# Three-branch mixer: filler in single column tiles behind each chain step, decays first, both softmax tiles in step, constant products in the norm sites

**Trace summary.** The page is one execution under the profiler, slowest core; times in us unless marked ns, Lnnn a source line. Parts: engine busy times, 40 slices in busy tenths (PEclk is TensorE's granted clock), DMA queues, the critical chain, the costliest instruction groups (busy, mean ns, idle before and its releaser), DMA issues.

```text
span 2418.1 us, 36974 instructions
## 1 busy us (share of the span) xinstructions
PE 2228.4 (92%) x15006; PEld 2040.6 (84%) x15006; DVE 1519.8 (63%) x1998; ACT 1156.6 (48%) x1494; POOL 11.0 (0%) x24
## 2 busy tenths in 40 slices
PE   2988989999897989999999989999999899989998
PEld 1977988997786888998998879986998889869986
DVE  6755658775765648775555777546654776467545
ACT  2453535554444544654443575444544654445443
POOL 0000000000000000000000000000000000000000
PEclk9998989999998889999999999999999989899998
DMA  7754634775563445565555445552655322135560
GB/s 279 259 180 138 204 107 165 245 232 192 212 229 137 167 139 192 168 194 187 193 185 172 157 148 189 184 190 88 237 186 175 122 93 71 36 105 205 184 190 36
DMA packets 109912, 409.28 MB, mean 169 GB/s; under 512 B 12304, under 2 KB 12304, under 8 KB 108208
## 3 DMA queue, kind: packets, MB, share of 16 engines
q1 hardware_dynamic: 107568, 392.22, 48.3%
q0 software_dynamic: 2176, 14.71, 1.7%
HBM read 405.83 MB, written 1.05 MB: 168 GB/s over the span
## 4 chain that ended last, share of the span: by engine, by line
PE 79%; DVE 12%; ACT 5%; issue 3%; DMA 1%; DVEq 0%; SPq 0%; ACTq 0%
PE psum L611 16%; PE psum L612 16%; PE psum L613 16%; PE psum L684 6%; PE psum L685 6%; PE psum L686 6%; ACT work L1229 2%; DVE cut_lo L1804 2%; DVE work L1761 2%; DVE work L1772 2%; PE psum L1027 1%; DVE work L1768 1%; ACT cut_hi L1238 1%; PE psum L656 1%; PE psum L658 1%
## 5 line engine op out<-in xcount | busy, mean ns | idle before, releaser
L1804 DVE TENSOR_TENSOR cut_lo<-raw,cut_hi 128x1024 fp32r<-128x1024 f32 x649 | 779.9, 1222 | 463.0 <-ACT cut_hi L1238 461.7
L611 PE MATMUL psum<-h_hi,cut_hi 128*128 128x256 f32 x3328 | 971.5, 292 | 47.8 <-DVE cut_lo L1804 42.0
L612 PE MATMUL psum<-h_lo,cut_hi 128*128 128x256 f32 x3328 | 961.3, 289 | 0.0
L613 PE MATMUL psum<-h_hi,cut_lo 128*128 128x256 f32 x3328 | 960.0, 288 | 0.0
L1238 ACT ACTIVATE cut_hi<-raw 128x1024 fp32r<-128x1024 f32 x649 | 664.8, 1053 | 460.5 <-PE psum L613 242.6
L611 PEld LDWEIGHTS psum<-h_hi,cut_hi 128*128 128x128 f32 x3328 | 658.2, 198 | 62.2 <-issue 50.5
L612 PEld LDWEIGHTS psum<-h_lo,cut_hi 128*128 128x128 f32 x3328 | 658.2, 198 | 1.4 <-issue 1.4
L613 PEld LDWEIGHTS psum<-h_hi,cut_lo 128*128 128x128 f32 x3328 | 657.0, 197 | 0.0
L684 PE MATMUL psum<-cut_hi,g_hi 128*128 128x512 f32 x656 | 259.6, 396 | 5.1 <-DVE cut_lo L1804 2.9
L685 PE MATMUL psum<-cut_lo,g_hi 128*128 128x512 f32 x656 | 258.3, 394 | 0.0
L686 PE MATMUL psum<-cut_hi,g_lo 128*128 128x512 f32 x656 | 258.1, 393 | 0.0
(11 more groups left out here) (167 smaller groups left out, 1857.0 us busy)
## 6 DMA issues: line engine op xcount, KB each, us to landing
raw<-in_stream SPq DMA_DIRECT2D x745, 512.0 KB, 4.3
work<-in_ln_rows POOLq DMA_DIRECT2D x6, 1024.0 KB, 5.3
work<-in_tab POOLq DMA_DIRECT2D x2, 1664.0 KB, 7.2
work<-in_tabc POOLq DMA_DIRECT2D x1, 1088.0 KB, 5.4
x_tok<-in_x POOLq DMA_DIRECT2D x1, 1024.0 KB, 10.0
work<-in_taba POOLq DMA_DIRECT2D x1, 1024.0 KB, 4.9
out<-x_tok SPq DMA_DIRECT2D x1, 1024.0 KB, 3.9
work<-in_c_row SPq DMA_DIRECT2D x1, 512.0 KB, 3.9
```

The source lines that it names most:

```text
L611: pe.matmul(out, hi, pair[0][:, k, :], start=first, stop=False)
L612: pe.matmul(out, hi, pair[1][:, k, :], start=False, stop=False)
L613: third = pe.matmul(out, lo, pair[0][:, k, :], start=False, stop=last)
L1804: dve.tensor_tensor(cut_lo[slot_of[n]], raw[s % RAW_SLOTS][:, :, :], cut_hi[slot_of[n]].bitcast(F32), ALU.subtract).then_inc(*LO(n))
```

**Starting point.**

- time, median of 3 runs: 2418.24 us (2417.82 to 2419.23)
- profiled execution's own time: 2420.21 us
- its span in the profile: 2418.1 us
- granted TensorE clock, mean of the execution: 0.949
- TensorE busy: 2228.4 us (92%)
- VectorE busy: 1519.8 us (63%)
- ScalarE busy: 1156.6 us (48%)
- chain that ended last, by engine: PE 79%, DVE 12%, ACT 5%
- bytes read from HBM, mean rate: 405.83 MB, 168 GB/s

**Computes.**

```python
h = modulate(rms_norm(x, norm1_g), shift1, scale1)
(rq, rk, rv, rg, gq, gk, gv, glr, gg, fq, fk, fv, ff) = jnp.split(h @ w_in, split_points, axis=-1)
ret = retention(heads(rq, RET_DK), heads(rk, RET_DK), heads(rv, RET_DV))
ret = head_group_norm(ret, ret_norm_g.reshape(N_HEADS, RET_DV)).reshape(b, s, BRANCH_W)
ret = jax.nn.silu(rg) * ret
log_a = jax.nn.log_sigmoid((glr @ w_gla_a2 + b_gla_a).astype(F32)) / GLA_TAU
gla_o = gla(heads(gq, GLA_DK), heads(gk, GLA_DK), heads(gv, GLA_DV), heads(log_a, GLA_DK))
gla_o = jax.nn.silu(gg) * rms_norm(gla_o, gla_norm_g).reshape(b, s, BRANCH_W)
fox_o = forgetting_attention(rms_norm(heads(fq, FOX_D), q_norm_g),
                             rms_norm(heads(fk, FOX_D), k_norm_g),
                             heads(fv, FOX_D), ff + b_fox_f).reshape(b, s, BRANCH_W)
y_br = jnp.einsum('bsnw,nwd->bsnd', jnp.stack([ret, gla_o, fox_o], axis=2), w_br)
gates = jax.nn.sigmoid(h @ w_mg + b_mg).reshape(b, s, N_BRANCH, D_MODEL)
mixed = jnp.sum(gates * y_br, axis=2) @ w_o
x = x + gate1[:, None, :] * mixed
```

**Change tried.** One driver, `drive_one`, gives the order of the mixer for all three engines. The filler now yields after each column tile (or half a token product), the gates (`mg`) are part of the same filler, and the fixed batches of filler between the branches become short. Filler and chain products take PSUM banks from separate pools (three and five banks). The log-sigmoids and running sums of both the `gla` and the `fox` branch (`decays`) run ahead of retention, with a tile of their own for the result. In `fox` the norms of q and k go together, and the two query tiles of the softmax run side by side, each with its own buffers; the exponent takes the negated maximum as its bias and sums its rows itself, one head at a time. In most of the norm sites TensorE multiplies constants (`keep_busy`) into a bank that is rewritten later.

```diff
+def drive_one(decays, retention, gla, fox, filler, finished):
+
+    until(filler, finished, "rk0")
+    weave(decays, filler, finished)
+    until(filler, finished, "rk2")
+    weave(retention, filler, finished)
+    until(filler, finished, "gk0")
+    weave(gla, filler, finished)
+    until(filler, finished, "fk2")
+    weave(fox, filler, finished)
+    until(filler, finished, "all")
+
+
+FILL_ONE = [("small", 0), ("rk", 0), ("rk", 2), ("rv", "tokens"), ("rg", 0), ("rg", 2), ("gq", 0), ("gk", 0),
+            ("gv", "tokens"), ("gg", 0), ("gg", 2), ("fq", 0), ("fq", 2), ("fk", 0), ("fk", 2), ("fv", "tokens")]
+FILL_ONE += [("mg", m) for m in range(0, 24, 2)]
...
@@ tensor
+            def token_steps(sec, pair, n, pool="all"):
...
+                    if k % 4 == 3:
+                        yield
...
+            def keep_busy(bank, n):
+
+                for _ in range(n):
+                    pe.matmul(bank[:, 3 * P:4 * P], B("ident"), B("ones"), start=True, stop=True)
+
             def site(sec, between=None):
 
                 plain = sec in ("down1", "pg0")
                 banks = [take(("turn", sec, i), V, "h" if plain else "y32", sec, 2 * i + 1) for i in range(4)]
+                if sec.startswith("down") and not plain:
+                    keep_busy(banks[3], 12)
                 for t in range(TT):
                     for n in range(2):
                         pe.wait_ge(*(V["x", sec, t, n] if plain else S["y0", sec, t, n]))
                         turn_tokens(sec, t, n, banks, x_tok if plain else norm.y0)
                     if t == 0 and between is not None:
                         between()
+                    elif t == 0 and not plain and sec != "start":
+                        keep_busy(banks[3], 14 if sec in GATED else 8)
+                if plain:
+                    keep_busy(psum[bank_of["acc", sec, 1, 1]], 12)
...
             def filling_one(l):
-                for name, m, done in FILL_ONE:
+
+                for name, m in FILL_ONE:
+                    sec = f"{name}{l}"
                     if m == "tokens":
-                        project_tokens(f"{name}{l}", h_pair, 4)
-                    else:
-                        project(f"{name}{l}", h_pair, KD, range(m, m + (1 if name == "small" else 2)), S, f"{name}{l}")
-                    if name != "small":
-                        yield done
+                        yield from token_steps(sec, h_pair, 4, pool="fill")
+                        continue
+                    t = take((sec, m), S, sec, m, pool="fill")
+                    n = 1 if name == "small" else 2
+                    for j in range(n):
+                        for k in range(KD):
+                            end = (sec, m) if k == KD - 1 and j == n - 1 else ()
+                            tile(sec, k, m + j, halves(t)[:, j, :], h_pair, k == 0, k == KD - 1, *end)
+                        yield f"{name}{m}" if j == n - 1 else None
...
+            def branch_norm(tag):
+                norm_sum(tag, "chain")
+                yield
+                yield
+                for h in range(0, 4, 2):
+                    spread(tag, h, "chain")
+                    yield
...
             def mixer_one(l):
                 project_early(f"rq{l}", h_pair, [(S, f"rq{l}", 0), (S, f"rq{l}", 2)], lambda k: V["h", "down0" if l else "start", k])
-                finished, filler = set(), filling_one(l)
-                until(filler, finished, "rv")
-                weave(retention(l), filler, finished)
-                until(filler, finished, "gg")
-                weave(gla(l), filler, finished)
-                until(filler, finished, "all")
-                filler = filling_gates(l)
-                weave(fox(l), filler, finished)
-                until(filler, finished, "all")
+                drive_one(decays(l), retention(l), gla(l), fox(l), filling_one(l), set())
...
@@ scalar
+                def exps(it):
+                    E = heads_of(one.E[it])
+                    nmx, sm = one.stat[it]
+                    act.wait_ge(*V["fox_max", l, it])
+                    for h in range(4):
+                        act.wait_ge(*S.newest())
+                        act.activation(E[:, h, :], E[:, h, :], ACT.Exp, bias=nmx[:, h:h + 1],
+                                       accum_out=sm[:, h:h + 1]).then_inc(*S("fox_exp", l, it))
...
@@ vector
             def retention(l):
                 t1 = heads_of(one.t_a)
                 dve.wait_ge(s_tab, TABLES[f"one{l}"])
+                dve.wait_ge(*S["gla_e", l])
...
+                scored(0, 0, 4)
+                highest(0)
+                yield
+                scored(1, 0, 2)
+                yield
+                shares(0)
+                scored(1, 2, 2)
+                highest(1)
+                yield
+                yield
+                shares(1)
+                yield
+                yield
```

More of the change, by code:

```diff
@@ L498, in build @@
         one.t_a, one.t_b, one.t_c = ar.get(1024), ar.get(1024), ar.get(1536)
-        one.rows, one.rows2, one.small = ar.get(T), ar.get(T), ar.get(64)
+        one.rows, one.rows2, one.small, one.decay = ar.get(T), ar.get(T), ar.get(64), ar.get(2, T)
+        assert ar.at <= WORK - D
         kw_next = work[:, one_start:one_start + 3 * 512].rearrange("p (n a t) -> p n a t", n=3, a=2)
@@ L510, in build @@
         one.sel = heads_of(C1("sel"))
+        one.E = [one.t_b[:, 0:512], one.t_a]
+        one.stat = [[one.small[:, 16 + 8 * it + 4 * i:20 + 8 * it + 4 * i] for i in range(2)] for it in range(TT)]
         ab = Views()
@@ L643, in project_tokens @@
             def project_tokens(sec, pair, n):
-                ts = [take((sec, t), S, sec, t) for t in range(TT)]
+                for _ in token_steps(sec, pair, n):
+                    pass
+            def token_steps(sec, pair, n, pool="all"):
+                ts = [take((sec, t), S, sec, t, pool=pool) for t in range(TT)]
                 for k in range(KD):
@@ L751, in spread, with values @@
                 mm.then_inc(*M("hn", tag, h))
-            def values(tag, heads, vals, sc, signal, *freed):
+            def values(tag, heads, vals, sc, signal, *freed, pool="all"):
                 for h in range(heads):
                     if h % 2 == 0:
-                        t = take((tag, h), signal, *freed, h)
+                        t = take((tag, h), signal, *freed, h, pool=pool)
                     o = halves(t)[:, h % 2, :]
@@ L774, in softmax_turned, with decays @@
+            def decays(l):
+                t = take(("gla_z", l), V, "gla_z", l, pool="chain")
+                pe.wait_ge(s_tab, TABLES[f"one{l}"])
+                pe.wait_ge(*S[f"small{l}", 0])
+                for j in range(2):
+                    mm = pe.matmul(halves(t)[:, j, :], one.wa2[32:48, j * P:(j + 1) * P], one.rows[32:48, :],
+                                   start=True, stop=True)
+                mm.then_inc(*M("gla_z", l))
                 yield
                 yield
-                Ev = E[:, 0:heads * P * (it + 1)].rearrange("p (h w) -> p h w", h=heads)
@@ L805, in retention @@
                 for h in range(4):
-                    t = take(("ret_s", l, h), V, "ret_s", l, h)
+                    t = take(("ret_s", l, h), V, "ret_s", l, h, pool="chain")
                     pe.matmul(t[:, 0:T], one.rk[:, h, 0:P], one.rq[:, h, :], start=True, stop=True)
@@ L813, in retention @@
                 pe.wait_ge(*S[f"rv{l}", 1])
-                values(("ret_v", l), 4, lambda h, t: one.rv[:, t, h * P:(h + 1) * P], one.sc, S, "ret_o", l)
+                values(("ret_v", l), 4, lambda h, t: one.rv[:, t, h * P:(h + 1) * P], one.sc, S, "ret_o", l, pool="chain")
                 yield
@@ L818, in retention @@
                 for h in range(0, 4, 2):
-                    t = take(("ret_c", l, h), S, "ret_c", l, h)
+                    t = take(("ret_c", l, h), S, "ret_c", l, h, pool="chain")
                     pe.matmul(t[:, :], B("center"), o[:, h:h + 2, :].rearrange("p a t -> p (a t)"), start=True,
@@ L822, in retention, with gla @@
                 yield
-                yield from head_norm(("ret", l))
-                for h in range(0, 4, 2):
-                    spread(("ret", l), h)
+                yield from branch_norm(("ret", l))
+            def gla(l):
                 yield
[L828 to L834, removed]
                 yield
@@ L839, in gla @@
                     j, lo = h // 2, (h % 2) * 64
-                    t = take(("gla_s", l, h), V, "gla_s", l, h)
+                    t = take(("gla_s", l, h), V, "gla_s", l, h, pool="chain")
                     for n in range(4):
@@ L852, in gla, with fox @@
                 pe.wait_ge(*S[f"gv{l}", 1])
-                values(("gla_v", l), 4, lambda h, t: one.gv[:, t, h * P:(h + 1) * P], one.sc, S, "gla_o", l)
+                values(("gla_v", l), 4, lambda h, t: one.gv[:, t, h * P:(h + 1) * P], one.sc, S, "gla_o", l, pool="chain")
                 yield
-                yield from head_norm(("gla", l))
```

(183 more changed lines are left out.)

188 lines of the change are left out of this document (54 added, 134 removed).

**After the run.** The edit saved 2.6% of the run time.

The changed kernel takes 2355.1 us, median of 4 runs (2351.85 to 2356.43), against 2418.48 us before: 0.9735 of the time, 95% interval 0.9723 to 0.9748. That is 63 us. The profiled execution has a span of 2353.5 us and a mean granted clock of 0.971 (0.949 before); TensorE is busy 95% of it (92% before).

A forecast was written before the change was run, and what follows sets the result against it. It took TensorE to bound the kernel in both mixers and summed 2418 - 58 (mixers) - 10 (sites) = 2350 us, range 2312 to 2396, with chances of 0.91 faster, 0.03 same, 0.06 slower.

The forecast's parts named there:

- The bound and its size: Both mixers: TensorE bounds; idleness and clock loss offer up to some 88 us, two thirds expected back, about 58 us.
- Which waits: First mixer: 23.5 us in five TensorE waits for weight remainders behind a chain step, longest 9.8 us; softmax wait 7.1 us.
- Thin filler: Mixers: each of some 37 chain steps leaves TensorE waiting 3 us, 111 us per mixer; half gives 2460 us; slower 0.06.
- The clock: Mixers: with all idle time inside half-speed stretches, the lower clock cost 16 us in the first, 12 us in the second.
- The sites: Norm sites: fourteen constant products take about 2.3 us, fitting a 4.16 us wait; some ten sites at 1 us, 10 us.
- the term of the mixers: Both mixers: two thirds of up to some 88 us expected back, about 58 us off the time.

**Why the prediction was right, and where its steps were wrong.**

The main cause of the 63 us is that TensorE no longer stands still beside the chains of the two mixers. Its idleness there fell from 67.1 to 17.6 us; in the kernel without the constant products it was 21.2 us, so some 46 of these 49.5 us belong to the chains. Its busy time at the lower clock fell from 88.2 to 42.0 us, worth 23.1 us. That the clock gained because TensorE stops less is argued, not shown: kernels with more idleness mostly spent more time at the lower clock, but not all (72.9 us with 41.6 us of idleness, 86.3 us with 38.4).

No single edit does it; parts of the change were undone one on top of the other. With the filler given out in pairs, so that it was used up before the chains ended, the kernel took 2370.9 us: 0.6% of the former time came back. With the two softmax tiles also one after the other it took 2375.3 us (0.2% more), with the decays also directly before gla 2394.8 us (0.8% more), and with the fox half of the decays moved into fox 2392.1 us (no more). With the former softmax arithmetic and one more step in the norms of fox it took 2412.2 us (0.8% more). That is 0.9957 of the former time, so that 84% of the gain was gone (2.65% less 0.43%, over 2.65%).

**The bound and its size.** The forecast said that TensorE bounds the mixers and that its idle time and its clock are what can be had, and took two thirds of 88 us, 58 us. The mixers gave 63.5 us. The step held, but that the sizes lie so close is in part luck. The traces show 67.1 us of idleness and 44.1 us of clock loss, 111 us in all, with the sites behind the mixers counted in. Of these 72.6 us came back, 65%, and 9.1 us went into added work, which the forecast left out.

**Which waits.** The forecast said that most of the idleness, 23.5 us in five waits of the first mixer, was waiting for weight remainders behind a chain step, the longest 9.8 us. That was read wrongly: the 9.8 us stand at the program's first weight product, ahead of every chain, and are still there (9.9 us). These are the three long ones of TensorE before, in the timeline:

```profile
52.21 0.55 PE L611 MATMUL psum<-h_hi,cut_hi 128*128 128x256 f32 x1 [9.85 <-DVE cut_lo L1804]
...
178.88 0.55 PE L611 MATMUL psum<-h_hi,cut_hi 128*128 128x256 f32 x1 [8.53 <-DVE cut_lo L1804]
...
232.65 0.55 PE L611 MATMUL psum<-h_hi,cut_hi 128*128 128x256 f32 x1 [4.25 <-DVE cut_lo L1804]
```

So 13.7 of the 23.5 us were left inside the first mixer, against 14.0 us of waits for the chains themselves, 3.2 and 2.4 us of it in the norm of gla and 7.1 us in the softmax. Around the wait of 8.5 us VectorE had chain work for only a part of the time: it stood still itself, first 4.22 us for ScalarE's log-sigmoid and then 1.88 us for `cut_hi`. This is VectorE before, in the timeline:

```profile
167.46 0.43 DVE L1766 TENSOR_SCALAR work<-work 128x512 f32<-128x512 f32 x1
...
172.10 0.69 DVE L1761 TENSOR_TENSOR work<-work 128x512 f32<-128x512 f32 x1 [4.22 <-ACT work L1229]
...
177.50 1.23 DVE L1804 TENSOR_TENSOR cut_lo<-raw,cut_hi 128x1024 fp32r<-128x1024 f32 x1 [1.88 <-ACT cut_hi L1238]
```

and ScalarE, in the same stretch:

```profile
168.11 1.28 ACT L1229 ACT_TABLE_LOAD   x1
...
170.05 1.28 ACT L1229 ACT_TABLE_LOAD   x1
...
172.14 1.28 ACT L1229 ACT_TABLE_LOAD   x1
...
176.43 3.88 ACT L1238 ACTIVATE cut_hi<-raw 128x1024 fp32r<-128x1024 f32 x4
```

Three table loads of 1.28 us stand between the functions, and the next weight parts, `cut_hi` and then `cut_lo`, come behind all of it, at 176.4 and 177.5 us. The changed kernel has the same chain, ahead of retention, and pays 3.5 and 5.7 us for it in the two mixers; with this chain alone moved back, directly before gla, the kernel took 2372.4 us, 0.6% of the former time more.

**Thin filler.** The forecast feared that some chain steps (the rotation, gla's decayed keys `kw`, the exponents) would outlast one column tile, and named as the way to a slower kernel that each of 37 steps would leave 3 us. Only the decays and the rotation leave a gap, 3.5 and 1.4 us in the first mixer, 5.7 and 1.7 us in the second. With thin steps the filler lasts until the chain ends; given out in pairs, so that it ran out, it left TensorE standing still at the end of gla, 1.8 us before the scores and 1.9 and 2.4 us at the steps of the norm.

**The clock.** The forecast put the loss to the lower clock at 16 and 12 us by laying all idle time into the slow stretches. The trace has 24.7 and 19.4 us, since most of the time at the lower clock in the mixers is busy time (88.2 of 123.4 us). Two thirds of the idle time was a little low (74% went) and of the clock's loss a little high (52%).

**The sites.** Here the forecast failed in size: 10 us from constant products at ten sites, because fourteen products would cost 2.3 us. That was the price of a transpose, one record in the profile; a constant product is two records, and fourteen cost 3.29 us, 0.235 us each. Outside the mixers, where 82 of the 110 stand, TensorE has 20.4 us more work than before, for 12.1 us of idleness and 9.6 us of clock loss taken away. All that is not mixer became 1.2 us shorter, and the kernel without any constant product took 2357.4 us, the same within the intervals. The total of 68 us against 63 came out near by luck, as the term of the mixers was low by 5 us and that of the sites high by 9.

**What to carry to other kernels.**

Where engines run in order, ask at each chain step whose queue the next filler stands in: a chain that makes VectorE wait for ScalarE also holds up the weight parts behind it, and TensorE then waits for its filler, however much filler is listed. Give out filler in steps thin enough that it lasts until the last chain ends, and try where the chain with the table loads stands: ahead of retention instead of directly before gla it was worth 0.6% here. A product that only fills a wait should be judged by what the next real product gains: here 7.95 us in place of 8.20 us from the first transpose to the next weight product, for 3.29 us of constant products.

**What the runs showed of the hardware that was not expected.**

The granted clock fell to its lower level (1.2 GHz) although the profile shows no idle time of TensorE. In the changed kernel, in the windows view:

```profile
220.00:259.00 39.00, 39.00 (x197) 34.90 (x197) 17.42 (x25) 15.05 (x29) 0.00 (x0) 0.69 0.30 100
```

TensorE is recorded busy for all 39 us, at a mean clock of 0.69; what it ran is the small products of fox (spreads and scores, many with four rows) and column tiles in turn. The kernel without the constant products runs the same order there and held 0.96, also without idle time:

```profile
225.00:259.00 34.00, 34.00 (x244) 31.10 (x243) 17.24 (x24) 19.12 (x34) 0.00 (x0) 0.96 0.43 138
```

The first constant product stands at 372.4 us, behind this stretch, so up to there the two kernels give TensorE the same work. In the second mixer the kernel without them was the slower one (busy 37.1 us at the lower clock, 12.1 us in the changed kernel). The Trainium skill, "TensorE: Matmul & The Clock Gate", section "HAM oscillation — how this bites in real kernels", ties the fall to idle gaps; in this stretch the measurement shows a fall without one, as far as the modelled ends of the products can tell. So some of the clock's part moved between executions of equal work. What differed between them is not shown, and differences of a few us between two of these kernels were not read as effects.
